# The B projection of a gated convolution in seven block products instead of eight

### What is the reference?

```python
def rms_norm(x, g):
    xf = x.astype(jnp.float32)
    y = xf * lax.rsqrt(jnp.mean(xf * xf, axis=-1, keepdims=True) + RMS_EPS)
    return (y * g.astype(jnp.float32)).astype(x.dtype)

def short_conv_mixer(h, w_in, conv_w, w_out):
    bcx = h @ w_in
    b_gate = bcx[..., :D_MODEL]
    c_gate = bcx[..., D_MODEL:2 * D_MODEL]
    xp = bcx[..., 2 * D_MODEL:]
    u = c_gate * xp
    u_conv = lax.conv_general_dilated(
        u, conv_w[:, None, :].astype(u.dtype), window_strides=(1,),
        padding=[(CONV_WIDTH - 1, 0)], dimension_numbers=('NWC', 'WIO', 'NWC'),
        feature_group_count=D_MODEL)
    return (b_gate * u_conv) @ w_out

h = h + short_conv_mixer(rms_norm(h, conv_norm[0]), ...)
h = h + swiglu(rms_norm(h, ffn_norm[1]), ...)
```

### What does the change do?

The chunks of a pair come in the order C, B, U. B stays plain in pair 0; in pairs 1 to 3 it takes the seven-product form, on banks 0 to 3, and its weights come in block order. B is no longer multiplied by the norm's inverse root; that factor is applied to the results of W_out, by a multiplication per tile ahead of the addition to x. The high part of W_out's operand is made by ScalarE (`mixed_hi`) where VectorE copied it. The semaphore `mix_made` and the reordering of ScalarE's and VectorE's programs belong to it. Of the diff, the core:

```diff
@@ TensorE
-            for c in range(0, 12, 3):
-                chunk(c % 2, [0, 1], A, ready=None if c else made)
-                if c == 0:
+            for pair in range(K_PAIRS):
+                s = pair % 2
+                chunk(s, [2, 3], A, ready=None if pair else made)
+                if pair:
+                    winograd(1 - s, UP_BANK, conv_block)
+                else:
                     stat(6, KD)
-                chunk((c + 1) % 2, [2, 3], A)
-                if c == 0:
+                    chunk(1, [0, 1], A)
                     pe.wait_ge(x_split, T.add("x", K_PAIRS))
-                winograd(c % 2, GATE_BANK, conv_block)
+                winograd(s, GATE_BANK, conv_block)
@@ ScalarE
+            def mixed_hi(m):
+
+                for b in range(2):
+                    act.wait_ge(mix_made, m + b + 1)
+                    take(tile(u_hi, m + b), mix_b[b])
...
+            for pair in range(1, K_PAIRS):
+                s = pair % 2
+                blocks_hi(1 - s)
+                sums_hi_of(1 - s)
+                taps(2 * pair - 2)
+                mixed_hi(2 * pair - 2)
+                banks_used(dict(b2=1, b3=1))
+                copy(1, 1)
+                copy(1, 5)
                 blocks_hi(s)
                 sums_hi_of(s)
+                copy(1, 6)
+                copy_last(1, 1 - s)
                 split(1 - s)
                 copy(0, 1)
                 copy(0, 5)
                 copy(0, 6)
                 copy_last(0, s)
@@ VectorE
-            def mixer_out(all_banks):
+            def mixer_out(all_banks, scale=None):
...
                     for h, b in enumerate(banks):
-                        add_result(b, 2 * c + h)
+                        if scale is not None:
+                            do(v.tensor_tensor(tile(work, h), bank[b][:, :], scale, ALU.mult))
+                    settle()
+                    for h, b in enumerate(banks):
+                        add_result(b, 2 * c + h, None if scale is None else tile(work, h))
...
+            def corners_b(s):
+
+                done(s)
+                b = UP_BANK
+                v.wait_ge(drained[b], T.add(f"b{b}"))
+                do(v.tensor_tensor(b_half(1, 1), copies[1][0], copies[1][1], ALU.add))
+                drain(b + 3, v.tensor_tensor(b_half(1, 0), bank[b + 3][:, 0:HT], copies[1][0], ALU.add))
+                settle()
+                landed(b + 1, b + 2, b + 3)
...
+            for pair in range(1, K_PAIRS):
+                s = pair % 2
+                corners(1 - s)
+                forms_split(1 - s)
+                conv_mix(2 * pair - 2)
+                done(s)
                 drained_part(mix_y, 2, rstd2)
+                mixed_rests(2 * pair - 2)
+                next_forms(s)
+                top_left(1, b_half)
+                forms_split(s)
+                top_right(1, b_half)
+                corners_b(1 - s)
                 split(1 - s)
+                if pair < K_PAIRS - 1:
+                    next_forms(s)
                 top_left(0, u_half)
                 top_right(0, u_half)
             corners(1)
             split(1)
             conv_mix(KD - 2)
+            mixed_rests(KD - 2)
 
             clear_acc()
-            mixer_out(CONV_OUT_BANKS)
+            mixer_out(CONV_OUT_BANKS, rstd[:, :])
```

More of the change, by code:

```diff
@@ L351, in build @@
         part_summed, u_made = sem("part_summed"), sem("u_made")
+        mix_made = sem("mix_made")
         gate_scaled, result_added = sem("gate_scaled"), sem("result_added")
@@ L1371, in taps @@
                     act.activation(mix_y[b], mix_u[b], ACT.Copy, scale=tap(CONV - 1, m + b)).then_inc(taps_started, 1)
[L1373 to L1377, removed]
+            def mixed_hi(m):
+                for b in range(2):
+                    act.wait_ge(mix_made, m + b + 1)
+                    take(tile(u_hi, m + b), mix_b[b])
+            blocks_hi(0)
+            sums_hi_of(0)
+            split(1)
+            copy(0, 1)
+            copy(0, 5)
+            copy(0, 6)
+            copy_last(0, 0)
+            banks_used(dict(b0=1, b1=1, b2=1, b3=1, b5=1, b7=1))
+            for pair in range(1, K_PAIRS):
[7 more added lines that the diff above has]
+                copy(1, 5)
                 blocks_hi(s)
                 sums_hi_of(s)
+                copy(1, 6)
+                copy_last(1, 1 - s)
                 split(1 - s)
@@ L1384, in _ @@
                 copy_last(0, s)
+                banks_used(dict(b1=1, b3=1, b5=1, b7=1))
             split(1)
             taps(KD - 2)
-            banks_used({f"b{b}": 4 for b in (0, 1, 2, 3, GATE_BANK + 1, GATE_BANK + 3)})
+            mixed_hi(KD - 2)
             mixer_out(CONV_OUT_BANKS, "ffn_norm1")
@@ L1721, in _, with add_result @@
             heads((HEADS - 2) * SEQ)
-            def add_result(b, m):
-                drain(b, v.tensor_tensor(at(xT, m), bank[b][:, :], at(xT, m), ALU.add))
+            def add_result(b, m, scaled_result=None):
+                drain(b, v.tensor_tensor(at(xT, m), bank[b][:, :] if scaled_result is None else scaled_result, at(xT, m), ALU.add))
             def add_scaled(b, m):
@@ L1898, in winograd_round, with mixed_rests @@
                 inner_product(f, 1, (UP_BANK + 3,))
-            def inner_operands(f, tiles):
+            def mixed_rests(m):
                 for b in range(2):
[L1902 to L1905, removed]
+                    taken()
+                    ready(lo(tile(u_lo, m + b), mix_b[b], tile(u_hi, m + b)))
+                all_ready()
             def inner_rests(ms):
@@ L2111, in conv_mix @@
                 for b in range(2):
[L2112 to L2115, removed]
+                    v.tensor_tensor(mix_b[b], mix_b[b], mix_y[b], ALU.mult).then_inc(mix_made, 1)
+                v.wait_ge(mix_made, m + 2)
             def drained_part(tiles, b0, scale):
@@ L2121, in drained_part, with b_half, next_forms @@
                 landed(b0, b0 + 1)
+            def b_half(m, half):
+                return mix_b[m][:, half * HT:(half + 1) * HT]
+            def corners_b(s):
[6 more added lines that the diff above has]
+                landed(b + 1, b + 2, b + 3)
+            def next_forms(s):
+                for n in range(2):
+                    wait(v, sums_split[n], T.now(f"sums{n}"))
+                forms(s)
             forms(0)
@@ L2131, in _ @@
             settle()
[L2132 to L2143, removed]
-                drained_part(mix_y, 2, rstd2)
+            drained_part(mix_y, 2, rstd2)
+            done(1)
+            for b in range(2):
+                drain(b, v.tensor_copy(mix_b[b], bank[b][:, :]))
+            landed(0, 1)
+            split(1)
+            next_forms(0)
+            top_left(0, u_half)
+            top_right(0, u_half)
+            for pair in range(1, K_PAIRS):
[4 more added lines that the diff above has]
+                done(s)
+                drained_part(mix_y, 2, rstd2)
+                mixed_rests(2 * pair - 2)
[4 more added lines that the diff above has]
+                corners_b(1 - s)
                 split(1 - s)
+                if pair < K_PAIRS - 1:
+                    next_forms(s)
                 top_left(0, u_half)
@@ L2236, in weight_stream @@
             for m in range(KD // 2):
-                for part in range(3):
+                for part in (1, 0, 2):
                     chunk = columns(w["conv_w_in"][0], span(part * D + m * 2 * P))
-                    yield block_order(chunk) if part == 2 else chunk
+                    yield block_order(chunk) if part == 2 or part == 0 and m else chunk
             for m in range(KD // 2):
```

### What does the profiler show before the change?

One profiled execution on the slowest core, in us unless ns is written; L12 is line 12 of the kernel. 1 busy time (PEld: TensorE's weight loads), 2 busy tenths in 40 slices (PEclk: granted clock), 3 DMA queues, 4 the chain that ended last, 5 costly groups with the idle time before them and its releaser, 6 DMA issues.

```text
span 1055.3 us, 18201 instructions
## 1 busy us (share of the span) xinstructions
PE 1047.5 (99%) x6910; PEld 958.1 (91%) x6910; DVE 888.9 (84%) x1267; ACT 544.3 (52%) x779; POOL 41.8 (4%) x24
## 2 busy tenths in 40 slices
PE   9999999999999999999999999999999999999998
PEld 8888888889999999889888888888999999988897
DVE  6777775999999998997888678689999999899685
ACT  6588773745544555633352323365455545563432
POOL 0232230000000000000000000000000000000000
PEclk9999999999999999999999999999999999999999
DMA  8121112232233222223223232232332333223212
GB/s 339 52 70 50 54 65 80 80 121 98 100 119 119 86 113 109 74 107 120 86 104 120 80 120 80 86 115 81 120 119 84 114 119 98 90 100 120 81 70 80
DMA packets 16970, 106.26 MB, mean 101 GB/s; under 512 B 1888, under 2 KB 2272, under 8 KB 6432
## 3 DMA queue, kind: packets, MB, share of 16 engines
q1 hardware_dynamic: 16560, 104.86, 27.5%
q10 hardware_dynamic: 288, 0.56, 0.2%
q0 software_dynamic: 80, 0.26, 0.1%
HBM read 103.59 MB, written 2.10 MB: 100 GB/s over the span
## 4 chain that ended last, share of the span: by engine, by line
PE 97%; DVE 1%; DMA 0%; ACT 0%; issue 0%; DVEq 0%
PE bank L501 32%; PE bank L502 31%; PE bank L503 31%; PE bank L668 1%; PE bank L654 0%; DMA first_raw<-weights_in 0%; PE bank L656 0%; PE bank L540 0%; PE bank L575 0%; DVE mid_lo L1502 0%; PE bank L897 0%; PE bank L909 0%; PE bank L554 0%; PE bank L546 0%; DVE second L1679 0%
## 5 line engine op out<-in xcount | busy, mean ns | idle before, releaser
L501 PE MATMUL bank<-x_hi,split 128*128 128x256 f32 (+1 forms) x704 | 204.3, 290 | 0.0
L502 PE MATMUL bank<-x_lo,split 128*128 128x256 f32 (+1 forms) x704 | 203.5, 289 | 0.0
L503 PE MATMUL bank<-x_hi,split 128*128 128x256 f32 (+1 forms) x704 | 203.5, 289 | 0.0
L502 PEld LDWEIGHTS bank<-x_lo,split 128*128 128x128 f32 x704 | 132.3, 188 | 3.0 <-issue 0.5
L501 PEld LDWEIGHTS bank<-x_hi,split 128*128 128x128 f32 x704 | 132.3, 188 | 3.0 <-issue 0.5
L503 PEld LDWEIGHTS bank<-x_hi,split 128*128 128x128 f32 x704 | 132.3, 188 | 2.5
L501 PE MATMUL bank<-x_hi,s_hi 128*128 128x256 f32 x480 | 134.3, 280 | 0.0
L502 PE MATMUL bank<-x_lo,s_hi 128*128 128x256 f32 x480 | 133.9, 279 | 0.0
L503 PE MATMUL bank<-x_hi,s_lo 128*128 128x256 f32 x480 | 133.9, 279 | 0.0
L1815 DVE TENSOR_TENSOR split<-raw,split 128x2048 fp32r<-128x2048 f32 x51 | 116.7, 2289 | 17.0 <-ACT split L1194 15.4
L1194 ACT ACTIVATE split<-raw 128x2048 fp32r<-128x2048 f32 x51 | 97.7, 1915 | 59.5 <-DVE work L1810 48.2
(11 more groups left out here) (280 smaller groups left out, 2366.8 us busy)
## 6 DMA issues: line engine op xcount, KB each, us to landing
raw<-weights_in SPq DMA_DIRECT2D x82, 1024.0 KB, 4.8
raw<-weights_in SPq DMA_DIRECT2D x12, 768.0 KB, 4.2
work<-x SPq DMA_DIRECT2D x4, 512.0 KB, 12.5
raw<-weights_in SPq DMA_DIRECT2D x4, 512.0 KB, 3.7
out<-head SPq DMA_DIRECT2D x3, 512.0 KB, 2.7
head<-head_in SPq DMA_DIRECT2D x1, 768.0 KB, 8.9
first_raw<-weights_in SPq DMA_DIRECT2D x3, 192.0 KB, 5.3
first_raw<-weights_in SPq DMA_DIRECT2D x1, 576.0 KB, 7.6
```

The lines of the kernel that those rows point to most:

```text
L501: pe.matmul(o, lhs[0], rhs[0], start=start, stop=False, skip_group_check=True)
L502: pe.matmul(o, lhs[0], rhs[1], start=False, stop=False, skip_group_check=True)
L503: return pe.matmul(o, lhs[1], rhs[0], start=False, stop=stop, skip_group_check=True)
```

### How long did it take before?

| what | value |
|---|---|
| time, median of 3 (lowest to highest) | 1059.04 us (1057.34 to 1060.87) |
| profiled execution: time, span | 1057.44 us, 1055.3 us |
| TensorE matmul busy | 1047.5 us (99%) |
| VectorE busy | 888.9 us (84%) |
| ScalarE busy | 544.3 us (52%) |
| granted TensorE clock, mean | 0.999 |
| 613.6 to 645.1 us (one pair), busy in 31.5 us | TensorE 31.50, VectorE 22.54, ScalarE 9.67 |
| 709 to 720 us (last results of W_out, gate chunk), busy in 11.0 us | TensorE 11.00, VectorE 8.64, ScalarE 6.41 |

### What happened to the run time?

Run time stayed within half a per cent, up by 0.22%.

The changed kernel takes 1060.86 us (median of 9 runs, 1059.59 to 1061.70), the kernel before in the same runs 1057.90 us: ratio 1.0022, 95% interval 1.0013 to 1.0032, about 2.3 us slower. The two medians lie 2.96 us apart, but runs of one kernel, before as after, fall into groups about 1.6 us apart, so the change is read from the ratio, and spans of single executions are not compared. The profiled execution took 1060.86 us, its span is 1059.1 us.

A forecast was written before the change was run, and what follows sets the result against it. The prediction took TensorE to bound the kernel, busy through the whole stage. Its terms, -3.3 + 4.65 + 0.7, gave about +2.1 us and a forecast of 1061.2 us, 8 times in 10 between 1058.8 and 1064.2.

The forecast's parts named there:

- The saving: TensorE's matmuls in pairs 1 to 3: three seven-product chunks of 9.8 us replace plain ones of 10.9 us, saving 3.3 us.
- The wait for the banks: At seven-product B's start, TensorE stands about 1.55 us per pair until VectorE drains C from banks 2 and 3; 4.65 us.
- VectorE must be there in time: Condition for the least bank wait: VectorE's work from U's end through the gated product takes 10.9 us, just a plain chunk.
- The stretch behind W_out: VectorE's added 1.3 us per pair of tiles delays the up chunk's split about 2 us, costing TensorE 0.7 us.
- the rival of the forecast: C's drain overlaps more, idle time takes the multiplications; saving beside half a microsecond of wait a pair: 1057.3 us, no separate chance.

### Why was the prediction right?

The main cause of the measured outcome: TensorE saves 3.3 us of matmuls and loses 5.3 us standing, three times 1.77 us, at the start of each seven-product B, until VectorE has drained banks 2 and 3, which the C chunk just ahead has filled. With those two banks opened only ahead of the block product that needs one, the kernel took 1059.04 us in place of 1060.86 us; with that, and with VectorE forming U's weight sums one step earlier, it took 1055.71 us, a ratio of 0.9970 to the kernel before. The forecast was 1061.2 us, slower, by this cause; 1060.86 us was measured. The ratio, 1.0022, lies in the class to which the forecast gave the largest chance, 0.62 for within 0.3%.

- **The saving: right.** Three seven-product chunks of 9.8 us for three plain ones of 10.9 us were to give 3.3 us. In the kernel without either wait the stage from the one norm's statistic to the other's took 167.57 us, before 170.86 us: 3.29 us less.
- **The wait for the banks: right in kind, a little small in size.** 1.55 us a pair was forecast, 1.77 us came. VectorE's drain takes 1.29 us as forecast; it began 0.27 us after TensorE could have gone on (C's last start at 647.39 us, 0.23 us for it, drain at 647.89 us), where the forecast had 0.2 us; its release took 0.15 us more, and the first matmul behind the wait is followed 0.07 us late, where the forecast had 0.06 us for both. The Trainium skill (Perfetto Trace Analysis, Matmuls) says that independent groups of matmuls should rotate through different banks, so that the evacuation of one overlaps the matmuls of the next. The traces agree: with U on banks 4 to 7 behind C TensorE's list of waits was empty, with B on C's banks it holds 4.6 us.
- **"VectorE must be there in time": right, narrowly.** The chain from U's corners to the gated product was summed to just a plain chunk, 10.9 us; in the trace VectorE was done at 647.53 us, 0.36 us before it could begin the drain. So the wait has its least size: the drain itself, not a late VectorE.
- **The stretch behind W_out: right that it costs little, wrong in place.** The forecast had the split of the SwiGLU's up chunk end 2 us later against TensorE and cost 0.7 us there. It slipped by 1.3 us: it ended 1.09 us ahead of the norm's statistic before (718.88 against 719.97 us) and 0.23 us behind its start after (723.65 against 723.42 us), and the statistic's own 0.45 us covered it. The forecast also had TensorE come for the chunk at 720.2 us; before, its first matmul stands at 720.43 us. The first matmul of the up chunk stands 0.45 us behind the statistic, before 0.46 us. What came instead is a wait of 0.3 us in the third seven-product chunk of the SwiGLU, for a copy of ScalarE. In a kernel that leaves out the multiplications by the root this wait is gone, but the time is 1060.88 us and the stage keeps its 172.84 us, so that they do not explain the loss; with order and root alone and B plain the kernel took 1059.04 us, 1.0004 of the one before. Here the rival of the forecast, that idle time takes the multiplications, was nearly right; its other half, a wait of only half a microsecond a pair, was not.
- **What the forecast did not see: a second wait behind the first.** With the banks opened late, TensorE loses 1.05 us a pair ahead of the last block product of B, for a copy that ScalarE makes only after the high parts of U's weights. In the changed kernel the bank wait comes earlier in the same chunk and covers it. The forecast of the change did not need it, as it shows only when the first wait is gone. So the banks alone give back 2.1 us of stage, not 5.3 us (172.84 to 170.72 us).

The sum of the terms as measured, -3.3 + 5.3 + 0.3 = +2.3 us, is the measured 1.0022 of some 1058 us; the forecast's was -3.3 + 4.65 + 0.7 = +2.1 us. That the two agree to 0.2 us is in part luck: the wait was put 0.65 us too low over the three pairs and the stretch behind W_out 0.4 us too high. That the time itself agrees to 0.3 us is luck too, since the forecast started from 1059.04 us, a median of three, and the kernel before took 1057.90 us in the nine runs.

### What carries over to other kernels?

When a chunk is given a cheaper form, ask which banks it opens at its first matmul and who filled them last: here the form that uses four banks was charged the drain of the chunk ahead of it, and no longer when the two banks that C had filled were opened where the first of them is needed; the kernel before had avoided it by an order that puts another group of banks next. Then ask what the next wait behind that one is: here two waits lay over one another, and only with both gone did the saved matmuls show as time. A saving of 1.1 us a chunk was turned into a loss by a wait of 1.77 us, of which the drain alone took 1.29 us.

### What did the runs show of the hardware that had not been expected?

A wait of TensorE cost more than its idle time in the profile's list of waits. In the changed kernel the list has 1.54 us for a wait whose starts are 1.71 us further apart than usual, and the next matmul came 0.07 us late as well, 1.77 us in all. With the two banks opened late, waits listed with 0.80 us cost 1.05 us, of which the next matmul's lateness is 0.10 us. Some 0.16 us of the difference is how the profile counts: it puts the end of a matmul of 512 columns 0.39 us behind its start, where the next start usually comes after 0.23 us. The granted clock stayed at full speed over these waits: the busy times of the changed kernel by window, over the three pairs (columns: window, sum, PE, PEld, DVE, ACT, POOL, granted clock, DMA share, GB/s), are

```profile
585.00:617.00 32.00, 30.51 (x216) 28.28 (x215) 25.97 (x34) 13.58 (x17) 0.00 (x0) 1.00 0.29 99
617.00:649.00 32.00, 30.73 (x216) 28.53 (x216) 26.06 (x33) 13.58 (x17) 0.00 (x0) 1.00 0.28 100
649.00:681.00 32.00, 31.68 (x221) 29.66 (x222) 22.74 (x30) 12.31 (x16) 0.00 (x0) 1.00 0.28 100
```

with a clock of 1.00 in each, the 2.4 GHz level.
